# Weight blocks of 1 MB instead of 512 KB, and four x columns at once in four PSUM banks

**Profiler page.** The page is one execution under the profiler, slowest core; times in us unless marked ns, Lnnn a source line. Parts: engine busy times, 40 slices in busy tenths (PEclk is TensorE's granted clock), DMA queues, the critical chain, the costliest instruction groups (busy, mean ns, idle before and its releaser), DMA issues.

```text
span 1032.5 us, 14143 instructions; the slowest of 8 cores (1025.4 to 1032.5 us)
## 1 busy us (share of the span) xinstructions
PE 857.7 (83%) x5638; PEld 417.9 (40%) x5638; DVE 314.7 (30%) x593; ACT 247.5 (24%) x385; POOL 310.1 (30%) x516
## 2 busy tenths in 40 slices
PE   5789999999999999999997658767677777776674
PEld 5457676766766666676531112111111111111111
DVE  5434556545464465545432030000000000000012
ACT  3324354343536335444320011000000000000000
POOL 1245545544363444525220012222222222200000
PEclk9889999999999999999999989999999999999998
DMA  9999999999999999999999999999999999999998
GB/s 280 339 327 329 322 298 318 306 321 332 329 332 325 331 327 329 332 323 330 330 325 335 327 337 322 343 322 329 331 328 336 323 338 324 337 317 333 322 332 294
DMA packets 92161, 335.90 MB, mean 325 GB/s; under 512 B 10240, under 2 KB 11328, under 8 KB 91712
## 3 DMA queue, kind: packets, MB, share of 16 engines
q1 hardware_dynamic: 92096, 335.00, 98.7%
HBM read 329.90 MB, written 5.06 MB: 324 GB/s over the span
## 4 chain that ended last, share of the span: by engine, by line
PE 46%; DMA 46%; SPq 2%; POOL 2%; DVE 2%; issue 1%; ACT 0%; ACTq 0%; POOLq 0%
DMA w_raw<-in_weights 46%; PE acc L602 20%; PE grp L613 7%; PE grp L614 7%; PE grp L615 7%; SPq L513 2%; PE ssd_b L708 1%; PE turned L627 1%; PE ssd_a L692 1%; POOL w_low L1201 1%; PE ssd_b L680 0%; PE ssd_c L680 0%; PE ssd_c L700 0%; POOL c L1209 0%; POOL c_step L1208 0%
## 5 line engine op out<-in xcount | busy, mean ns | idle before, releaser
L602 PE MATMUL acc<-w_raw,x 128*36 128x512 f32 (+1 forms) x704 | 184.8, 615 | 77.9 <-DMA w_raw<-in_weights 73.0
L613 PE MATMUL grp<-x_pack,w_high 128*128 128x258 f32 x640 | 185.8, 290 | 4.0 <-POOL w_low L1201 3.8
L614 PE MATMUL grp<-x_pack,w_high 128*128 128x258 f32 x640 | 182.0, 284 | 0.0
L615 PE MATMUL grp<-x_pack,w_low 128*128 128x258 f32 x640 | 180.0, 281 | 0.0
L1201 POOL TENSOR_TENSOR w_low<-w_raw,w_high 128x384 fp32r<-128x384 f32 x81 | 109.3, 1357 | 218.7 <-ACT w_high L754 206.8
L602 PE MATMUL acc<-w_raw,x_back 128*50 128x512 f32 x704 | 166.9, 610 | 6.3 <-issue 6.3
L613 PEld LDWEIGHTS grp<-x_pack,w_high 128*128 128x128 f32 x640 | 120.6, 188 | 33.0 <-issue 27.2
L602 PE MATMUL acc<-w_raw,hidden 128*36 128x512 f32 x344 | 94.6, 625 | 41.2 <-DMA w_raw<-in_weights 41.2
L615 PEld LDWEIGHTS grp<-x_pack,w_low 128*128 128x128 f32 x640 | 122.4, 191 | 0.0
L614 PEld LDWEIGHTS grp<-x_pack,w_high 128*128 128x128 f32 x640 | 121.6, 190 | 0.0
L602 PEld LDWEIGHTS acc<-w_raw,x 128*36 128x36 f32 x704 | 29.6, 114 | 214.1 <-DMA w_raw<-in_weights 198.7
(11 more groups left out here) (209 smaller groups left out, 756.0 us busy)
## 6 DMA issues: line engine op xcount, KB each, us to landing
w_raw<-in_weights SPq DMA_DIRECT2D x617, 512.0 KB, 16.7
x_raw<-in_x SPq DMA_DIRECT2D x4, 516.0 KB, 9.5
state_s<-in_state SPq DMA_DIRECT2D x1, 2048.0 KB, 22.2
out_ssm_p<-state_p SPq DMA_DIRECT2D x1, 2048.0 KB, 19.1
out_ssm_s<-state_s SPq DMA_DIRECT2D x1, 2048.0 KB, 19.3
w_raw<-in_weights SPq DMA_DIRECT2D x4, 256.0 KB, 18.4
constants<-in_constants SPq DMA_DIRECT2D x1, 396.0 KB, 14.4
params<-in_params SPq DMA_DIRECT2D x1, 385.0 KB, 13.3
```

Of the source, the lines that this page charges most:

```text
L602: ins = pe.matmul(acc[n % 2][at:at + slab_tokens(n), 0:cols], standing(kind, i, k), raw[:, s % RING, j * cols:(j + 1) * cols], start=k < 2 ...
L613: pe.matmul(out, whi[:, SPLITS[s] % HIGHS, c], x_pack[:, k, 0, :], start=first, stop=False)
L614: pe.matmul(out, whi[:, SPLITS[s] % HIGHS, c], x_pack[:, k, 1, :], start=False, stop=False)
L615: ins = pe.matmul(out, wlo[:, s % RING, c], x_pack[:, k, 0, :], start=False, stop=last)
```

**Timings so far.**

| what | before |
|---|---|
| median of 3 runs | 1028.4 us (1026.73 to 1047.67) |
| the profiled execution: its time, its span on the slowest core | 1034.29 us, 1032.5 us |
| spans of the 8 cores | 1025.4 to 1032.5 us |
| TensorE, VectorE, ScalarE, GpSimd busy | 857.7, 314.7, 247.5, 310.1 us |
| bytes moved, mean rate | 335.90 MB, 325 GB/s |
| weight transfers of 512 KB, issue to landing | 617, 16.7 us |
| chain that ended last, by engine | PE 46%, DMA 46% |

**Reference program.**

```python
proj = x @ w_in
z, xbc, dt_raw, pool_in, gate_raw = jnp.split(proj, IN_SPLITS, axis=-1)
xbc, new_conv = causal_dwconv(xbc, s_conv, conv_w, conv_b)          # width 4
xs, bm, cm = jnp.split(jax.nn.silu(xbc), (D_INNER, D_INNER + N_GROUPS * D_STATE), axis=-1)
y, new_ssm = ssd_scan(xs, dt, a, bm, cm, s_ssm)                     # 8 groups, chunks of 128 tokens
y = gated_rmsnorm(y + d_skip * xs, z, norm_w)
y_a, (y_b, new_pool) = y @ w_br, pool_mix(pool_in, s_pool, start_pos, w_pool, pool_scale)
mix = (g_a * y_a + g_b * y_b) @ w_out                               # g: sigmoid of the gate columns
x1 = layer_norm(ALPHA * x + mix, ln1_g, ln1_b)
h, new_ffn = causal_dwconv(x1 @ w_up, s_ffn, fconv_w, fconv_b)      # width 3
x2 = layer_norm(ALPHA * x1 + (silu(hg) * hv) @ w_down, ln2_g, ln2_b)
```

**Patch.** A slot of the ring is a block of 1 MB with 8 KB rows (the ring has 7), used in two steps of 512 KB; it is freed when both are used. A group's four x tiles are one 512-wide slab that fills four PSUM banks at once, two 128-row parts of the contraction a step; B columns of four groups are such a slab as well, ahead of groups 0 and 3. The four banks are evacuated together before the next such slab begins. One PSUM bank is left for all scan steps, which are split further and placed anew. The plain slabs are dealt out anew among the groups. The last block comes in steps of 512 KB.

```diff
-SLOT = 1024
+SLOT = 2048
+STEP = 1024
-RING = 14
+RING = 7
...
+RUNS = (
+    (B_SLAB, (("c", 0), ("c", 1))),
+    (X_SLAB, (("z", 0), ("gate", 0))),
+    (X_SLAB + 1, (("gate", 1), ("pool", 0), ("z", 1))),
+    (X_SLAB + 2, (("gate", 2), ("pool", 1), ("z", 2))),
+    (B_SLAB + 1, (("branch", 0),)),
+    (X_SLAB + 3, (("z", 3), ("gate", 3))),
...
-        grp = [ctx.enter_context(nc.psum_tensor(f"grp{i}", [P, WIDE], F32)) for i in range(2)]
-        turn, s_a, s_b, s_c = (ctx.enter_context(nc.psum_tensor(name, [P, WIDE], F32))
-                               for name in ("turned", "ssd_a", "ssd_b", "ssd_c"))
+        grp = [ctx.enter_context(nc.psum_tensor(f"grp{i}", [P, WIDE], F32)) for i in range(GT)]
+        turned, ssd = (ctx.enter_context(nc.psum_tensor(name, [P, WIDE], F32)) for name in ("turned", "ssd"))
...
-            def load(s):
-                if s >= RING:
-                    sp.wait_ge(used, s - RING + 1)
-                part = slice(0, columns(s))
-                sp.dma_start(raw[:, s % RING, part], A["weights"][s, :, part]).then_inc(raw_in[s % RING], 16)
+            def load(n):
+                at, first, cols = LOADS[n]
+                if at >= RING:
+                    sp.wait_ge(used, FIRST_STEP[at - RING + 1])
+                to = raw[:, 2 * (at % RING) + first:2 * (at % RING + 1)].rearrange("p s c -> p (s c)")[:, 0:cols]
+                sp.dma_start(to, A["weights"][BLOCKS[at], :, first * STEP:first * STEP + cols]
+                             ).then_inc(raw_in[signal_of(n)], 16)
...
+            def split_step(s, n, part):
+                per_step = STEP // WIDE
+                if part == 0:
+                    at_least(pe, tile_out, GT * ORDER[n])
+                tiles = [(grp[t][:, 0:XT], GT * j + t, per_step * part + j) for j in range(per_step) for t in range(GT)]
+                standing_weights(s, [(out, c, k, k == 0, k == KT - 1) for out, c, k in tiles], P)
...
+            def evacuate(n, t):
...
+                act.wait_ge(used, LAST["slab", n] + 1)
+                at_least(act, conv_step, CONV_K * (GT * (order - 1) + t + 1))
+                at_least(act, rows_saved, order)
...
+                act.activation(u6[:, t, CONV_K - 1:], grp[t][:, 0:T], ACT.Copy)
```

More of the change, by code:

```diff
@@ L65 @@
 UP_SLABS = (JF + 1) // 2
-SLABS, SLOTS = [], [("dt", 0, 0)]
+SLABS, SLOTS, BLOCKS = [], [("dt", 0, 0)], [0]
 BATCHES = ((0, 1), (2, 3), (4, 5), (6,), (7,))
 BATCH_OF = {g: b for b, groups in enumerate(BATCHES) for g in groups}
[L72 to L80, removed]
+X_SLAB, B_SLAB = D_INNER // WIDE, 2 * D_INNER // WIDE
+PER_B = WIDE // P
+RUNS = (
[5 more added lines that the diff above has]
+    (X_SLAB + 3, (("z", 3), ("gate", 3))),
+    (X_SLAB + 4, (("pool", 2), ("gate", 4), ("z", 4))),
+    (X_SLAB + 5, (("z", 5), ("branch", 1), ("gate", 5))),
+    (X_SLAB + 6, (("pool", 3), ("gate", 6), ("z", 6))),
+    (X_SLAB + 7, (("gate", 7), ("z", 7), ("branch", 2))),
 )
-BEHIND_GROUPS = (*(("poolw", r) for r in range(4)), ("gate", 7), ("branch", 3), ("branch", 4))
+BEHIND_GROUPS = (*(("poolw", r) for r in range(4)), ("branch", 3), ("branch", 4))
 def _slab(kind, i, k_tiles, cols=WIDE):
@@ L91, in _slabs @@
 def _slabs(kind, i):
+    first = len(SLOTS)
     if kind == "branch":
@@ L97, in _slabs @@
         _slab(kind, i, 4 if kind == "poolw" else KT)
[L102 to L110, removed]
+    return range(first, len(SLOTS))
+for _i, _parts in RUNS:
+    _split = _slabs("z", _i)
+    _light = [b for part in _parts for b in _slabs(*part)]
+    for _n, _b in enumerate(_split):
+        BLOCKS.append(_b)
+        BLOCKS.extend(_light[len(_light) * _n // len(_split):len(_light) * (_n + 1) // len(_split)])
+_behind = len(SLOTS)
 for _part in BEHIND_GROUPS:
@@ L119, with columns, signal_of, landed @@
 N_SLOTS = len(SLOTS)
+BLOCKS.extend(range(_behind, N_SLOTS))
+def columns(b):
+    what, n, part = SLOTS[b]
+    if what == "dt":
+        return STEP
+    _, _, k_tiles, cols = SLABS[n]
+    return min(SLOT, (k_tiles - part * (SLOT // cols)) * cols)
+STEPS, STEP_AT, FIRST_STEP = [], [], []
+for _at, _b in enumerate(BLOCKS):
+    _what, _n, _part = SLOTS[_b]
+    FIRST_STEP.append(len(STEPS))
+    for _h in range(-(-columns(_b) // STEP)):
+        STEPS.append((_what, _n, 2 * _part + _h))
+        STEP_AT.append((_at, _h))
+N_STEPS = len(STEPS)
+FIRST_STEP.append(N_STEPS)
+LOADS = [(at, 0, columns(b)) for at, b in enumerate(BLOCKS)]
+LOADS[-1:] = [(len(BLOCKS) - 1, h, min(STEP, columns(BLOCKS[-1]) - h * STEP)) for h in range(N_STEPS - FIRST_STEP[-2])]
+LOAD_OF = [max(n for n, (at, first, _) in enumerate(LOADS) if at == a and first <= h) for a, h in STEP_AT]
+def signal_of(load):
+    at, first, _ = LOADS[load]
+    return 2 * (at % RING) + first
+def landed(s):
+    load = LOAD_OF[s]
+    return signal_of(load), 16 * sum(signal_of(n) == signal_of(load) for n in range(load + 1))
+def place_of(s):
+    at, h = STEP_AT[s]
+    return 2 * (at % RING) + h
 SLAB_OF = {(kind, i): n for n, (kind, i, _, _) in enumerate(SLABS)}
 OF_X = ("c", "z", "gate", "pool")
-SPLIT = [what != "slab" for what, _, _ in SLOTS]
+B_AT = (0, 1, 2, 3, 0, 1, 2, 4)
+B_BEFORE = {4: 0, 5: 1, 6: 2, 7: 2}
+SPLIT_SLABS = [SLAB_OF["z", i] for i, _ in RUNS]
+ORDER = {n: o for o, n in enumerate(SPLIT_SLABS)}
+SPLIT = [what == "dt" or n in ORDER for what, n, _ in STEPS]
 SPLITS = np.cumsum([0] + SPLIT).tolist()
-SPLIT_SLOTS = [s for s, split in enumerate(SPLIT) if split]
+SPLIT_STEPS = [s for s, split in enumerate(SPLIT) if split]
+LIGHT = np.cumsum([0] + [n not in ORDER for n in range(len(SLABS))]).tolist()
+LIGHT_SLABS = [n for n in range(len(SLABS)) if n not in ORDER]
 SUMS = 4 * (len(BATCHES) - 1)
@@ L127 @@
 BY_VECTOR = [kind == "branch" for kind, _, _, _ in SLABS]
[L128 to L141, removed]
+TURNS = np.cumsum([0] + [not p and n not in ORDER for n, p in enumerate(PART_SUM)]).tolist()
+COPIED = np.cumsum([0] + [not v and n not in ORDER for n, v in enumerate(BY_VECTOR)]).tolist()
+LAST = {(what, i): s for s, (what, i, _) in enumerate(STEPS)}
+FFN_ROWS_BEHIND = LOAD_OF[LAST["slab", SLAB_OF["out", 0]]] + RING
 C_CONV = 0
@@ L184 @@
[L184 to L194, removed]
+    ("pool", "steps", "end", -8), ("pe", "seg_first", "end", -1), ("pe", "seg_second", "end", 0),
@@ new lines @@
+    ("act", "decays_first", "end", 0), ("act", "decays_second", "end", 1), ("pool", "sample_diagonals", "end", 2), ("pe", "b_and_rows", "first", 0),
+    ("act", "b_turned", "first", 2), ("act", "sample_rows_out", "first", 2),
+    ("dve", "mask_cb", "end", 2), ("dve", "mask_decays", "first", 4), ("act", "silu_x", "turn", -2),
+    ("pe", "x_turned_first", "turn", -1), ("dve", "x_by_dt_first", "turn", 0), ("pe", "x_turned_second", "turn", 0),
+    ("dve", "x_by_dt_second", "turn", 1), ("pool", "x_to_end_first", "turn", 1), ("pool", "x_to_end_second", "turn", 2),
@@ new lines, with anchors @@
+    ("pool", "sample_state", "turn", 2), ("pe", "y_heads", "turn", 3), ("act", "y_out", "turn", 4),
+    ("pe", "state", "turn", 5), ("act", "state_out", "turn", 6), ("dve", "gate_y", "turn", 6),
+    ("pe", "y_squares", "turn", 9), ("dve", "y_mean_square", "turn", 10), ("act", "y_std", "turn", 11),
+    ("dve", "normalise", "turn", 12),
+)
+LAST_FIRST, LAST_TURN = 2, 11
+def anchors(n):
+    end = LAST["slab", n]
+    behind = [s for s in SPLIT_STEPS if s > end]
+    if not behind:
+        return dict(end=end, first=end + LAST_FIRST, turn=end + LAST_TURN)
+    return dict(end=end, first=behind[1], turn=behind[3])
@@ L211, in put @@
     def put(engine, slot, *stage):
-        if engine == "pe" and stage[0] in FULL_WIDTH and any(t >= slot for t in TILE_SLOTS):
-            slot = min(t for t in TILE_SLOTS if t >= slot)
-        elif engine == "pe" and slot in TILE_SLOTS and slot + 1 in TILE_SLOTS:
+        if engine == "pe" and stage[0] not in FULL_WIDTH and slot in SPLIT_STEPS and slot + 1 in SPLIT_STEPS:
             slot += 1
@@ L219, in plan @@
         put(engine, AFTER_START[name], name)
-    for g in range(G):
[L221 to L230, removed]
+    for n in SPLIT_SLABS:
+        begin = anchors(n)
+        spread = 1 if begin["turn"] - begin["first"] < 10 else 2
+        for t in range(WIDE // P):
+            put("act", begin["first"], "evacuate", n, t)
+            put("dve", begin["first"] + t * spread, "convolve", n, t)
+        put("pool", begin["first"], "save_rows", n)
+        if SLABS[n][1] >= B_SLAB:
+            put("act", begin["first"] + 4 * spread, "silu_b", n)
+    for g in range(G):
+        begin = anchors(SLAB_OF["z", X_SLAB + g])
+        for engine, name, anchor, offset in GROUP_STAGES:
+            put(engine, begin[anchor] + offset, name, g)
     for n, (kind, i, _, _) in enumerate(SLABS):
+        if n in ORDER:
+            continue
         e = LAST["slab", n]
-        ahead = AHEAD if e < LAST["tile", G * GTILES - 1] else 3
+        ahead = AHEAD if e < SPLIT_STEPS[-1] else 3
         if PART_SUM[n]:
@@ L481, in slab_out @@
```

(130 more changed lines are left out.)

249 lines of the change are left out of this document (119 added, 130 removed).

**Predicted.** The prediction took TensorE to bound the kernel up to 532 us and weight transfers from there on. From 1028.4 us it took off 10 us for rate and 2 us before 532 us: 1016 us, range 996 to 1037 us in 8 of 10.

**Outcome.** The kernel now needs 3.0% more time.

The changed kernel took 1058.67 us (median of 4 runs, 1056.93 to 1061.77) against 1027.63 us before: 1.0304 times the time, 95% interval 1.0287 to 1.032. It is slower by 3%, where the prediction had 1016 us. Times are medians of all runs, and ratios leave out the runs of a slower state that either kernel shows now and then, with a lower granted clock on some cores.

The account below looks back on a forecast made before the run.

Parts of the forecast that it names:

- the term of the first stretch: Up to 532 us, TensorE and DMA both full: less state-space work and smoother supply give perhaps 2 us.
- The reading that TensorE bounds this stretch: Up to 532 us the chain of waits runs through TensorE, which caps any gain there.
- A small misreading: Up to 532 us: a split slot of 24 products takes 2.84 us, so 81 of them make 230 us.
- The rival that was named: TensorE waits for evacuations, 4 us at each of 10 wide slabs, 40 us, ending at 1068 us; slower by over 2%: 0.15.
- The transfers: From 532 to 1019 us, almost only weight transfers: 8 KB rows give 2% more rate, 10 us.

**Why the prediction was wrong.**

**The main cause.** The change placed the steps of the state-space scan and the evacuation of four PSUM banks, in the programs of ScalarE, VectorE and GpSimd, right ahead of the preparation of the next split weights (rounding, and making their low parts). Each of these engines works through its program in order, so they stood for scan results, or evacuated, while weights lay unprepared (in the case looked at closely they had landed 11.7 us before), and TensorE stood for them: 27.0 us ahead of such products after the first 60 us, against 4.0 us before. With the preparation placed three steps sooner on all three engines, and the evacuation five to nine steps sooner for all slabs but the last, and nothing else changed, the changed kernel took 1038.96 us instead of 1069.66 us: 0.9964 instead of 1.0266 times the kernel before, which ran beside it on the same chip each time (1042.74 and 1040.8 us). So undoing the placement wins back the whole net loss. It does not win back all of the first stretch: of the 42 us by which the last split product came later than before (547.9 against 505.5 us, on different chips) it won back 25.8 us.

**The step that failed** is the term of the first stretch, in which TensorE and the DMA engines are both full. The prediction gave it a gain of perhaps 2 us, from "a little less state-space work and smoother supply", and put the waits that the new placement brings at nothing. It lost 45 us up to the last split product (505.5 to 550.7 us). Of these, 23 us are the longer waits. About 6 us are plain products that now come ahead of it (864 records instead of 836, 0.22 us each). About 9 us, an estimate from the granted clock of 0.97 instead of 0.99 over 440 us, are products at a lower clock. About 4 us, also an estimate, were lost in the first 60 us, in which the changed kernel did as many split products but only 40 plain records instead of 56. The remaining 3 us are not allotted. The reading that TensorE bounds this stretch was right, and it should have set the odds: where TensorE has no slack, each wait that a new placement brings goes straight to the end.

A small misreading had no part in it: the prediction took 2.84 us for the 24 products of a split step, which is the time from the first start to the last one; the next instruction starts 3.05 us behind the first, so the 81 split steps come to 247 us and not 230 us.

**The rival that was named** had the direction and the place: TensorE waits for evacuations with four banks filled at once and one bank left for the scan, 4 us at each of 10 slabs, 1068 us in all; a time slower by over 2% got a chance of 0.15. That its total came within 10 us of the 1058.67 us measured is luck: evacuations made 10.8 us and not 40 us, and the gain in rate, which it left out, was there. The larger part of the waits, 16.2 us for late low parts, was not foreseen. It could have been looked for in the diff, where ScalarE's read-outs of scan products, mostly placed five to eleven slots of 512 KB behind these products (an output of the scan at +33 behind a product at +27), now stand one or two steps behind them. That one bank forces this closeness was only argued; what is shown is that with the same one bank the net loss goes away.

**The transfers** came out as forecast in direction and size. The prediction took 2% more rate, 10 us. The rate from 640 to 1000 us rose from 330 to 339 GB/s, 2.7%; on two other chips the changed kernel moved 328 GB/s with 512 KB transfers and 335 GB/s with 1 MB, 2.1%. No run separates longer rows from larger transfers. With the 1 MB blocks alone, in nearly the order of work of before, the kernel took 0.9935 times its time, 7 us less. In the changed kernel, of the 23 us won behind the last split product about 12 us are the rate and 11 us are seven steps of 512 KB that were used ahead of it instead (28 records at four a step, 3.7 MB at 330 GB/s); both are estimates.

**What to carry to other kernels.**

When a bank or a buffer is taken from a chain of steps, look at what stands behind its read-out in the same engine's program: if that is the preparation of the bottleneck's next input, the read-out's wait becomes the bottleneck's wait. Place such preparation ahead of the read-outs, as early as the data is there and no earlier, and do so on every engine of the chain at once: here moving ScalarE's rounding alone (1.0287 times the kernel before), or its rounding and evacuation (1.0244), gained nothing clear of noise over the change (1.0266), since the next engine was then the last. A stretch in which the bottleneck and the memory are both full has no slack to pay for a new wait, so a reordering there is a risk before it is a gain.

**What the hardware showed that was not expected.**

A wait of TensorE could cost more than its length. After a wait of 1.81 us, and 1.3 us of products, the products ran for 3.2 us at 0.21 us each instead of 0.12 us, with a granted clock of 0.59 in the window of 4 us around them: most of it was at 1.2 GHz and the rest at 2.4 GHz. Of the seven waits of 1.8 us or longer between 60 and 551 us six came with such a stretch, which began within the wait or right behind it, with a granted clock of 0.57 to 0.66 in the 4 or 5 us around it; behind the one that ended at 205 us the clock stayed at 1.00. From 60 to 500 us the granted clock was 0.99 before, 0.97 in the changed kernel (0.98 when it ran again), and 1.00 in the one with helpers and evacuation placed sooner. The 19.1 us of waits that this placement removed brought the last split product forward by 25.8 us, and the clock is the likely reason for the difference. The Trainium skill, in "TensorE: Matmul & The Clock Gate", Part 1, says that the clock passes either half or all of its pulses according to how busy TensorE has been; the two paces in this trace agree.

Doubling the size of each transfer and of its rows brought only 0.65% of the time. 512 KB transfers with 4 KB rows already moved 330 to 331 GB/s on each of eight cores from 640 to 1000 us, with a DMA share of 1.00, so the queue was not short of transfers there. The Trainium skill, in "DMA: Bandwidth & Descriptors", under "Measured", has the rule "Batch DMAs to ≥1 MiB for ≥75% of peak", from numbers of a single core. Here, with a ring of 14 slots of 512 KB on all eight cores, the step to 1 MB was worth 2.1 to 2.7% of the rate.
